# Turning the normed latents of a hybrid decoder layer by transposing DMAs in blocks 2 to 7

## Chip, cores and metric

One Trainium2 chip, all 8 cores. Each core computes one of the 8 sequences of the batch, with no exchange between cores. The metric is the device time of one execution in microseconds (us), taken from the slowest of the 8 cores.

## What is computed

A decoder layer: latent attention and retention side by side over one normed input, one output projection, then a SwiGLU feed-forward. Cut to what matters here:

```python
h = rmsnorm(x, pre_norm_mix) * (1 + sc1) + sh1
z = h @ w_in                                   # (S, 2208)
cq, ckv, kpe, rq, rk, rv, rg = split(z)        # 384, 256, 32, 256, 256, 512, 512
q = (rmsnorm(cq, q_a_norm) @ w_q_b)            # 8 heads of 64 + 32
kv = (rmsnorm(ckv, kv_a_norm) @ w_kv_b)        # keys and values, 8 heads of 64 + 64
...                                            # rope, causal softmax attention, retention
mix = concat([rmsnorm(o_attention), o_retention]) @ w_out
x = x + g1 * rmsnorm(mix, post_norm_mix)
...                                            # feed-forward with 2816 hidden columns
```

S is 4096 rows, D_MODEL 1024. The normed `cq` (384 columns) and `ckv` (256 columns) are the latents of this text.

## The kernel before

The sequence is cut into 8 blocks of 512 rows, and each block into 4 row tiles of 128. Row tiles are numbered 0 to 31. TensorE needs the contracted dimension on the partitions, so everything that enters a projection has to be turned from rows on partitions to columns on partitions.

The work has four stages. The opening loads weights and computes the modulation. Then blocks 0 and 1 are projected. Then comes attention, block after block (`attend`), as a list of items: an item is one 128x512 score matmul (`S`), its exponential on ScalarE (`E`) and its 4 value matmuls (`PV`). From block 5 on an item is a pair of these, with an exponential of 1024 columns. Between the items stands other work as filling: the input projection of later blocks, keys and values and queries, retention, and from block 5 the output projection. The last stage is the feed-forward (`ffn`).

The steps that the change and the prediction speak of, by the name in the program:

- `Z0`, `Z1` ... `Z4` of a row tile project the normed input: `Z0` gives the query latent (384 columns), `Z1` the key latent (256) and the shared rope key (32). ScalarE squares them, GpSimd makes the root, and `ZN` writes the normed latents as bf16 to `cqn0..3` and `ckn0..3`, one buffer for each row tile of a block.
- `L0`, `L1`, `L2` of a block turn them on TensorE by transposing matmuls against `identb`: `L0` turns `ckn` (8 matmuls), `L1` two thirds of `cqn` (8), `L2` the last third (4) and the rope key `kpn` (4). The result lies in PSUM as bf16; ScalarE copies `L0` to `ckT` and `L1` to `cqT[0:1024]`, VectorE copies `L2` to `cqT[1024:1536]` and `kpT`.
- `V` and `K` of a block (keys, values) read `ckT`; `QA`, `QB`, `QN` (queries) read `cqT`.
- `LO` on SP stores `kpT`, and for the blocks that can't be used at once also the turned latents, to DRAM: `ckT` of blocks 5 and 6, `cqT` of blocks 6 and 7 (`kdirect`, `qdirect`). `CL` and `CQ` load them again. `KP` loads the rope keys of a block, repeated for 8 heads, into `KT`.
- On SP stand too `RO` (stores a retention tile), `WL` (loads a piece of the output weight, two buffers in turn, each scaled by GpSimd before the next load may start), `G1L`, `YL`, `OL`, `OK` (loads for the output projection) and `QO` (16 small DMAs of rotated queries).

What sets the order: `make_plan` writes one list of steps. Each engine takes its own steps from it, and `turns` shifts each step by an entry of the table `MOVED` (engine, kind of step, one number for each step of that kind): negative is earlier. Engines work strictly in their order; a step that waits holds all steps behind it, and on SP that holds every DMA behind it. Buffers: one `ckT`, one `cqT`, so a block's latents can be turned only when the last reader (`K`, `QN`, or the store) of the block before is done. `Z0` and `Z1` of the next block's first row tile may write `cqn0` and `ckn0` only when these have been turned; ScalarE waits for that.

The feed-forward already uses a transposing DMA: `P2X` turns a normed tile of 128x1024 (`xn2b`) into `h2Ta` or `h2Tb` in one DMA issued by SP.

The waits of the parking steps before the change:

```python
elif kind == "CQ":
    s = a[0]
    sp.wait_ge(K.sem("cq_out"), 16 * K.qparked(8))
    if s:
        sp.wait_ge(*K.gone("QN", s - 1, 3))
    go(K.cqT, dr["cqT"][s], "cq_in")
```

Of the kernel before, what the change touches and what calls it, by code (L numbers as in the profile page):

```python
# [13 lines left out]
T = 4096  # L14
# [19 lines left out]
LOOK = 2  # L34


def bcast(v, dims):
# [62 lines left out]
    },  # L100
    "act": {
# [2157 lines left out]
```

## Time and profile before

| | |
|---|---|
| median of 3 runs | 1965.95 us (1962.86 to 1969.9) |
| the profiled execution | 1963.4 us |
| its span on the slowest core (core 5) | 1961.8 us |
| spans of the 8 cores | 1944.3 to 1961.8 us |
| mean granted TensorE clock of the cores | 0.988 to 0.993 |
| TensorE busy on core 5 | 1837.9 us, 94% |
| ScalarE, VectorE, GpSimd busy | 46%, 44%, 27% |

A row of the profile's lists names the line of the kernel, the engine (PE is TensorE, PEld its weight load, ACT ScalarE, DVE VectorE, POOL GpSimd, SPq the queue of SyncE), the operation, what it writes and reads (buffer numbers left out), how many there are, and their busy time and mean. A bracket `[5.83 <-DMA cqT<-cqT_scr]` is idle time of the engine just before the row and what ended it. Times are from the start of the span. Matmuls overlap, so what a matmul takes of TensorE's time is read from the distance of starts. The blocks' places on core 5, by the start of their first score matmul: block 2 at 318.8, block 3 at 428.5, block 4 at 535.8, block 5 at 654.6, block 6 at 768.9, and the feed-forward starts at 1023.9 us.

### The profile page before, as it was taken

The page shows a single profiled execution, that of the slowest core. Times are in us where ns is not written, and L with a number is a line of the kernel's source. Part 1 is how long each engine was busy: PE and PEld are TensorE (multiplying, and loading weights), DVE is VectorE, ACT ScalarE, POOL GpSimd, SP SyncE. Part 2 cuts the span into 40 slices and gives each one's busy share as a digit, 9 for nine tenths or more (in the row PEclk, how much of TensorE's full clock was granted, in tenths as well). Part 3 has the DMA queues.
Part 4 walks back from the last instruction along what each step waited for, and adds up shares of the span by engine and source line. Part 5 has one row for each costly group of instructions (what it writes and reads, how often), then busy time and mean ns, then how long its engine had stood idle before and what let it go on. Part 6 is the DMA issues. An engine that isn't in the chain of part 4 may idle for free.

```text
span 1961.8 us, 40963 instructions; the slowest of 8 cores (1944.3 to 1961.8 us)
## 1 busy us (share of the span) xinstructions
PE 1837.9 (94%) x13520; PEld 968.4 (49%) x13520; DVE 869.1 (44%) x1942; ACT 906.4 (46%) x1496; POOL 539.0 (27%) x875
## 2 busy tenths in 40 slices
PE   1779889999999899999999999999999999999998
PEld 1344555556565455565554444444444444444443
DVE  4477666786655656555456232122222212122121
ACT  2536477677777688888881221121212212121111
POOL 3264443433423233334333130201102020110202
PEclk9889999999999899999999999999999999999999
DMA  9876543231111633645889650131303112130202
GB/s 213 197 161 144 132 108 91 68 80 53 51 55 50 176 114 129 172 136 159 190 184 175 126 172 0 65 86 39 112 1 123 28 70 81 44 108 1 87 1 75
DMA packets 120113, 199.01 MB, mean 101 GB/s; under 512 B 38248, under 2 KB 69608, under 8 KB 119912
## 3 DMA queue, kind: packets, MB, share of 16 engines
q1 hardware_dynamic: 89384, 163.05, 26.7%
q0 software_dynamic: 30528, 33.36, 11.7%
q8 instruction: 117, 1.92, 0.4%
q14 instruction: 84, 0.69, 0.1%
HBM read 167.67 MB, written 50.53 MB: 111 GB/s over the span
## 4 chain that ended last, share of the span: by engine, by line
PE 84%; DMA 5%; ACT 3%; issue 2%; DVE 2%; SPq 1%; POOL 1%; another core or an unknown queue 0%; POOLq 0%; ACTq 0%; DVEq 0%
PE bank L883 83%; DMA W<-w 2%; PE bank L886 2%; ACT PT L1153 2%; SPq L1890 1%; ACT PS L1153 1%; DMA wof<-wout 1%; DMA cqT<-cqT_scr 1%; DMA xt<-x 1%; DVE rs L1340 0%; DVE KT L1351 0%; POOL qp L1695 0%; DMA kpT_scr<-kpT 0%; POOL lst L1695 0%
## 5 line engine op out<-in xcount | busy, mean ns | idle before, releaser
L883 PE MATMUL bank<-Q,KT 96*128 96x512 bf16 (+3 forms) x1152 | 355.3, 362 | 23.9 <-ACT PS L1153 15.7
L1153 ACT ACTIVATE PT<-bank 128x1024 bf16<-128x1024 f32 x318 | 309.4, 1022 | 59.3 <-PE bank L883 57.8
L1153 ACT ACTIVATE sgt<-bank 128x512 bf16<-128x512 f32 x176 | 105.2, 598 | 469.7 <-PE bank L883 469.7
L883 PE MATMUL bank<-Wd,h1T 128*128 128x512 bf16 x1408 | 305.2, 379 | 0.0
L1340 DVE TENSOR_TENSOR h1T<-bank,sgt 128x512 bf16<-128x512 f32 x176 | 121.6, 691 | 398.8 <-PE bank L883 394.3
L883 PE MATMUL bank<-W,hT 128*128 128x512 bf16 (+2 forms) x1280 | 274.9, 355 | 24.3 <-DMA W<-w 8.1
L1153 ACT ACTIVATE PS<-bank 128x512 bf16<-128x512 f32 x420 | 236.0, 599 | 83.7 <-PE bank L883 81.9
L883 PE MATMUL bank<-h2Ta,KT 128*128 128x512 bf16 x1024 | 222.6, 379 | 0.0
L883 PE MATMUL bank<-h2Tb,KT 128*128 128x512 bf16 x1024 | 221.7, 379 | 0.0
L883 PEld LDWEIGHTS bank<-Wd,h1T 128*128 128x128 bf16 x1408 | 137.7, 98 | 166.2
L883 PEld LDWEIGHTS bank<-W,hT 128*128 128x128 bf16 x1280 | 114.2, 99 | 110.9 <-issue 31.0
L1348 DVE SCALAR_TENSOR_TENSOR tt<-bank,dst,G2b 128x512 f32<-128x512 f32 x64 | 45.1, 746 | 268.7 <-POOL dst L1695 268.7
L1153 ACT ACTIVATE junk<-bank 128x512 bf16<-128x512 f32 x64 | 38.2, 597 | 269.0 <-PE bank L883 269.0
L1695 POOL TENSOR_TENSOR dst<-dst 128x1 f32<-128x1 f32 x32 | 6.2, 193 | 562.8 <-ACT junk L1153 562.8
L883 PEld LDWEIGHTS bank<-h2Tb,KT 128*128 128x128 bf16 x1024 | 100.2, 98 | 120.8
L883 PEld LDWEIGHTS bank<-h2Ta,KT 128*128 128x128 bf16 x1024 | 100.0, 98 | 119.9
L883 PEld LDWEIGHTS bank<-V,PT 128*128 128x128 bf16 x2544 | 118.1, 97 | 68.5 <-issue 1.1
L883 PEld LDWEIGHTS bank<-Q,KT 96*128 96x128 bf16 x1152 | 100.8, 98 | 98.3 <-issue 43.2
L883 PE MATMUL bank<-V,PT 128*128 128x65 bf16 x2544 | 128.7, 193 | 0.0
L883 PE MATMUL bank<-Wo,yT 128*128 128x512 bf16 x512 | 128.6, 379 | 0.1
L883 PEld LDWEIGHTS bank<-V,PS 128*128 128x128 bf16 x1680 | 100.1, 97 | 52.4 <-issue 2.3
L883 PE MATMUL bank<-V,PS 128*128 128x65 bf16 x1680 | 119.2, 193 | 0.6 <-ACT PS L1153 0.5
(190 smaller groups left out, 2240.7 us busy)
## 6 DMA issues: line engine op xcount, KB each, us to landing
xr<-x_scr SPq DMA_DIRECT2D x64, 512.0 KB, 3.9
ox<-x SPq DMA_DIRECT2D x32, 512.0 KB, 4.1
x_scr<-ox SPq DMA_DIRECT2D x32, 512.0 KB, 3.9
out<-xr SPq DMA_DIRECT2D x32, 512.0 KB, 2.9
xt<-x SPq DMA_DIRECT2D x28, 512.0 KB, 4.5
yg_scr<-yn SPq DMA_DIRECT2D x32, 256.0 KB, 2.1
wadb<-w_ada POOLq DMA_DIRECT2D x8, 1024.0 KB, 11.6
yg<-yg_scr SPq DMA_DIRECT2D x32, 256.0 KB, 3.8
```

The costliest lines, as they stand in the source:

```text
L883: return pe.matmul(out, lhsT=l, rhs=r, start=first, stop=final, **kw)
L886: return pe.transpose(out=out, in_=src, identity=K.identb)
L1153: return act.activation(out=out, in_=src, func=func, **kw)
L1340: return dve.tensor_tensor(out=out, in0=p, in1=q, op=op)
L1348: return dve.scalar_tensor_tensor(out=out, in0=p, scalar=s, in1=q, op0=op0, op1=op1)
L1695: return pool.tensor_tensor(out=out, in0=p, in1=q, op=op)
L1890: return sp.dma_start(out=out, in_=src).then_inc(K.sem(sem), 16)
```

## The change

For blocks 2 to 7 (`TURNED = 2`) `L0` and `L1` are gone, and `L2` only turns `kpn`. In their place SP gets `CK` (4 transposing DMAs `ckn` to `ckT`, 128x256 each) and `CT` (4 transposing DMAs `cqn` to `cqT`, 128x384 each). Who waited for the copies out of PSUM now waits for the DMAs. The table `MOVED` is new for most steps on all engines.

```diff
+TURNED = 2
...
 def latents(sb):
-    return [("L0", sb), ("L1", sb), ("L2", sb), ("LO", sb)]
+    return ([("CK", sb), ("CT", sb), ("L2", sb)] if sb >= TURNED else [("L0", sb), ("L1", sb), ("L2", sb)]) + [("LO", sb)]
...
+    def keys_turned(self, t):
+
+        return (self.sem("ck_turned"), 64 * (t - TURNED + 1)) if t >= TURNED else self.gone("L0", t)
+
+    def queries_turned(self, s):
+        return (self.sem("cq_turned"), 64 * (s - TURNED + 1)) if s >= TURNED else self.gone("L1", s)
...
             pe.wait_ge(*K.got("kpn", sb * 4 + 3))
-            for j in range(4):
-                tr(pb[:, j * 128:(j + 1) * 128], K.cqn[j][:, 256:384])
+            if sb < TURNED:
+                for j in range(4):
+                    tr(pb[:, j * 128:(j + 1) * 128], K.cqn[j][:, 256:384])
...
                 if K.kdirect(t):
-                    pe.wait_ge(*K.gone("L0", t))
+                    pe.wait_ge(*K.keys_turned(t))
...
                 if K.qdirect(s):
-                    pe.wait_ge(*K.gone("L1", s))
-                    pe.wait_ge(*K.gone("L2", s))
+                    pe.wait_ge(*K.queries_turned(s))
+                    if s < TURNED:
+                        pe.wait_ge(*K.gone("L2", s))
...
             if tb >= 4 and tb % 4 == 0:
-                act.wait_ge(*K.full("L1", tb // 4 - 1))
-                act.wait_ge(*K.full("L2", tb // 4 - 1))
+                if tb <= 4 * TURNED:
+                    act.wait_ge(*K.full("L1", tb // 4 - 1))
+                    act.wait_ge(*K.full("L2", tb // 4 - 1))
+                else:
+                    act.wait_ge(*K.queries_turned(tb // 4 - 1))
...
-            cp(K.cqT[:, 1024:1536], pb[:, 0:512])
+            if sb < TURNED:
+                cp(K.cqT[:, 1024:1536], pb[:, 0:512])
...
+        elif kind == "CK":
+            sb = a[0]
+            sp.wait_ge(*K.gone("Z1", sb * 4 + 3))
+            if K.kparked(sb):
+                sp.wait_ge(K.sem("ck_out"), 16 * K.kparked(sb))
+            if P.lasttenant[name] is not None:
+                sp.wait_ge(*K.gone("K", P.lasttenant[name], 3))
+            for j in range(4):
+                sp.dma_start_transpose(out=K.ckT.rearrange("p (c n) -> p c n", c=2)[:, :, j * 128:(j + 1) * 128],
+                                       in_=K.ckn[j]).then_inc(K.sem("ck_turned"), 16)
+        elif kind == "CT":
+            sb = a[0]
+            sp.wait_ge(*K.gone("Z0", sb * 4 + 3))
+            sp.wait_ge(K.sem("cq_out"), 16 * K.qparked(sb)) if not K.qdirect(sb - 1) else sp.wait_ge(*K.gone("QN", sb - 1, 3))
+            for j in range(4):
+                sp.dma_start_transpose(out=K.cqT.rearrange("p (c n) -> p c n", c=3)[:, :, j * 128:(j + 1) * 128],
+                                       in_=K.cqn[j]).then_inc(K.sem("cq_turned"), 16)
...
             if not K.kdirect(sb):
-                sp.wait_ge(*K.gone("L0", sb))
+                sp.wait_ge(*K.keys_turned(sb))
                 go(dr["ckT"][sb], K.ckT, "ck_out")
             if not K.qdirect(sb):
-                sp.wait_ge(*K.gone("L1", sb))
+                sp.wait_ge(*K.queries_turned(sb))
                 go(dr["cqT"][sb], K.cqT, "cq_out")
...
-        "QA": (0, -6, 8, 2, -8, -12, -4, -8),
+        "QA": (0, -6, 14, 4, -8, -8, -16, -8),
...
+        "CK": (4, 1, 2, 1, -2, 7),
+        "CT": (1, -1, 2, 1, 3, -2),
```

TensorE's list is the same up to the end of block 2's projection; in all it loses 120 matmuls (13,520 before), ScalarE 12 copies and VectorE 6, and SP issues 48 DMAs more. Two places where the order moves:

SP, between the store of retention tile 29 and the load of block 6's query latents (`cqT<-cqT_scr`, step `CQ`). `wof` are the pieces of the output weight (`WL`), `kpT_scr<-kpT` and `cqT_scr<-cqT` are `LO` of block 7, `KT<-kpT_scr` the repeated rope keys (`KP`). Before, from the eighth `wof` behind retention tile 30 on:

```order
L1890 DMA wof_177<-wout 128x512
L1890 DMA wof_176<-wout 128x512
L1890 DMA kpT_scr<-kpT 32x512
L1890 DMA cqT_scr<-cqT 128x1536
L1890 DMA yg_scr<-yn_111 128x512
L1890 DMA G1b<-g_scr 128x1024
L1890 DMA wof_177<-wout 128x512
L1890 DMA KT<-kpT_scr 32x8x512 x2
L1890 DMA wof_176<-wout 128x512
L1890 DMA cqT<-cqT_scr 128x1536
```

Now, from the third of block 7's four key transposes on:

```order
L1982 DMA_TRANSPOSE ckT<-ckn_147 128x2x128
L1982 DMA_TRANSPOSE ckT<-ckn_148 128x2x128
L1910 DMA wof_177<-wout 128x512
L1910 DMA wof_176<-wout 128x512
L1910 DMA kpT_scr<-kpT 32x512
L1910 DMA cqT_scr<-cqT 128x1536
L1910 DMA wof_177<-wout 128x512
L1910 DMA KT<-kpT_scr 32x8x512 x2
L1910 DMA wof_176<-wout 128x512
L1910 DMA cqT<-cqT_scr 128x1536
L1910 DMA yg_scr<-yn_111 128x512
L1910 DMA G1b<-g_scr 128x1024
```

The store of `kpT` and `cqT` stands two `wof` loads earlier, behind the seventh piece instead of the ninth, with the four key transposes of block 7 between the fifth and the sixth; the retention store `yg_scr` and `G1b` have moved behind the load of `cqT`.

TensorE, where block 6's first query projection (`QA`, `cqT,Wq`) stands. `Q_88` is read by scores of block 4, `Q_89` by scores of block 5. Before:

```order
L883 MATMUL bank<-V,PS_93 128x65 x4
L883 MATMUL bank<-V,PS_94 128x65 x4
L883 MATMUL bank<-V,PS_95 128x65 x4
L883 MATMUL bank<-Q_89,KT 128x512
L883 MATMUL bank<-trib,identb 128x128
L883 MATMUL bank<-Q_89,KT 128x384
L883 MATMUL bank<-trib,identb 128x128
L883 MATMUL bank<-Q_89,KT 128x128
L883 MATMUL bank<-trib,identb 128x128
L883 MATMUL bank<-Q_89,KT 128x512 x2
L883 MATMUL bank<-cqT,Wq 128x512 x3
```

Now:

```order
L893 MATMUL bank<-Q_88,KT 128x512
L893 MATMUL bank<-V,PS_94 128x65 x4
L893 MATMUL bank<-Q_88,KT 128x512
L893 MATMUL bank<-V,PS_95 128x65 x4
L893 MATMUL bank<-cqT,Wq 128x512 x3
L893 MATMUL bank<-Q_88,KT 128x512
L893 MATMUL bank<-V,PS_90 128x65 x4
L893 MATMUL bank<-Q_88,KT 128x512
L893 MATMUL bank<-V,PS_91 128x65 x4
L893 MATMUL bank<-cqT,Wq 128x512 x3
L893 MATMUL bank<-Q_88,KT 128x512
```

It stood after the first two items of block 5 and now stands after item 415, four before block 4's last (item 419): six attention items earlier.

## Rows read from the trace of the kernel before

**Rows 1.** Spans and granted TensorE clock of two of the cores.
```profile
core 0: 1951.0 us, clock 0.990
...
core 5: 1961.8 us, clock 0.988
```
**Rows 2.** Waits of TensorE on core 5: total us, times, longest.
```profile
PE bank L883 <- ACT PS L1153: 16.2, 40, 1.8
...
PE bank L883 <- DMA cqT<-cqT_scr: 5.8, 1, 5.8
```
**Rows 3.** Stretches: PE, PEld, DVE, ACT, POOL busy; clock; DMA share; GB/s.
```profile
250.00:450.00 200.00, 189.05 (x1755) 112.91 (x1752) 144.14 (x396) 140.26 (x279) 81.51 (x153) 1.00 0.31 83
450.00:650.00 200.00, 193.40 (x1993) 120.60 (x1992) 122.83 (x352) 156.39 (x306) 69.74 (x138) 1.00 0.20 61
...
650.00:660.00 10.00, 4.58 (x41) 2.58 (x40) 3.79 (x12) 4.96 (x8) 0.69 (x1) 0.76 0.65 125
660.00:670.00 10.00, 7.46 (x60) 3.84 (x61) 2.58 (x4) 4.61 (x5) 4.33 (x5) 0.73 1.02 308
```
**Rows 4.** TensorE in order of time, block 4's latents: start, us, what.
```profile
389.40 0.61 PE L886 MATMUL bank<-identb,ckn 128*128 128x128 bf16 x8
389.85 0.61 PE L886 MATMUL bank<-identb,cqn 128*128 128x128 bf16 x8
390.30 0.38 PE L883 MATMUL bank<-Q,KT 96*128 96x512 bf16 x1
...
390.64 0.39 PE L886 MATMUL bank<-identb,cqn 128*128 128x128 bf16 x4
390.96 0.40 PE L886 MATMUL bank<-identb,kpn 128*32 128x128 bf16 x4
```
**Rows 5.** TensorE in order of time: its longest idle beside the latents.
```profile
247.90 0.38 PE L883 MATMUL bank<-Q,KT 96*128 96x512 bf16 x1 [1.33 <-ACT PS L1153]
...
318.83 0.38 PE L883 MATMUL bank<-Q,KT 96*128 96x512 bf16 x1 [0.62 <-ACT PS L1153]
...
325.67 1.89 PE L883 MATMUL bank<-ckT,Wk 128*128 128x512 bf16 x8 [0.97 <-DVE kpT L1351]
```
**Rows 6.** ScalarE's copies of turned keys: busy, mean ns, idle before.
```profile
L1153 ACT ACTIVATE ckT<-bank 128x1024 bf16<-128x1024 bf16 x8 | 8.2, 1026 | 2.0 <-PE bank L886 2.0
```
**Rows 7.** The feed-forward's transposing DMAs: issue ns (min, median, max), landing.
```profile
L2098 SPq DMA_TRANSPOSE h2Tb<-xn2b x16: 1217/1221/1700, 1108.2 to 1754.8; - x16
...
DMA to landing us min/median/max: 3.0/3.1/5.9
```
**Rows 8.** The latents of block 3 in time, on ScalarE and on TensorE.
```profile
308.67 0.48 ACT L1153 ACTIVATE ckn<-bank,lst 128x256 bf16<-128x256 f32 x1
...
317.60 0.61 PE L886 MATMUL bank<-identb,ckn 128*128 128x128 bf16 x8
```
**Rows 9.** The chain that ended last, from the seventh load of Wo's pieces on.
```profile
637.68 2.77 DMA wof<-wout
...
641.80 4.14 DMA kpT_scr<-kpT
...
647.51 14.41 DMA cqT<-cqT_scr
```
**Rows 10.** TensorE in order of time around block 6's first query projection.
```profile
649.88 0.38 PE L883 MATMUL bank<-Q,KT 96*128 96x512 bf16 x1 [0.27 <-ACT PS L1153]
...
655.20 1.03 PE L883 MATMUL bank<-Q,KT 96*128 96x512 bf16 x2
662.06 1.44 PE L883 MATMUL bank<-cqT,Wq 128*128 128x512 bf16 x3 [5.83 <-DMA cqT<-cqT_scr]
```
**Rows 11.** Landing of rope-key loads: block 5's, alone; the two issued at 646.06 and 646.54.
```profile
DMA to landing us min/median/max: 7.5/7.5/7.5
...
DMA to landing us min/median/max: 9.0/11.4/13.8
```
**Rows 12.** Landing of cqT's DMAs after 600 us on core 0.
```profile
DMA to landing us min/median/max: 2.8/3.1/11.0
```

More of the change, by code:

```diff
@@ L325, in add @@
             self.tenant = key[0]
-        if kind in ("CL", "L0"):
+        if kind in ("CL", "L0", "CK"):
             self.lasttenant[name] = self.tenant
@@ L1218, in scalar_program @@
             if tb >= 4 and tb % 4 == 0:
-                act.wait_ge(*K.full("L0", tb // 4 - 1))
+                if tb <= 4 * TURNED:
+                    act.wait_ge(*K.full("L0", tb // 4 - 1))
+                else:
+                    act.wait_ge(*K.keys_turned(tb // 4 - 1))
             if tb >= 2:
@@ L1519, in vector_program @@
                 dve.wait_ge(K.sem("kp_out"), 16 * sb)
-                dve.wait_ge(K.sem("cq_out"), 16 * K.qparked(sb)) if not K.qdirect(sb - 1) else dve.wait_ge(*K.gone("QN", sb - 1, 3))
-            cp(K.cqT[:, 1024:1536], pb[:, 0:512])
+                if sb < TURNED:
+                    dve.wait_ge(*K.gone("QN", sb - 1, 3))
+            if sb < TURNED:
+                cp(K.cqT[:, 1024:1536], pb[:, 0:512])
             cp(K.kpT[0:32, :], pb[0:32, 512:1024]).then_inc(*K.tell_gone(*name))
@@ L2058, in sync_program @@
                 sp.wait_ge(*K.got("yn", 31))
-                sp.wait_ge(*K.full("L1", 7))
+                sp.wait_ge(*K.keys_turned(7))
+                sp.wait_ge(*K.queries_turned(7))
                 sp.wait_ge(*K.full("L2", 7))
```

228 rows, old and new, of the table MOVED are left out of this document.

## The prediction

> **What bounds the kernel now.** I read the cores first. All clocks are about 0.99, but the spans differ by 18 us; core 5 is the slowest and core 0 ends 11 us earlier [rows 1]. The time is that of the slowest core, so the sum below is made on core 5. Then the page's busy shares: TensorE 94%, no other engine half. The stretches show where it is less: it is busy for 189 of 200 us from 250 to 450 and for 193 of 200 from 450 to 650, with ScalarE at 140 and 156 [rows 3]. So in the part that the change touches TensorE is the bound with little slack, and ScalarE, which takes one exponential for each item, comes second. The one hole is from 650 to 670 us: TensorE is busy 4.6 and 7.5 us of 10, and the granted clock drops to 0.76 and 0.73 [rows 3]. The list of waits and the order of time name it: the first query projection of block 6 waits 5.83 us for the load of its parked latents [rows 2, 10]. The chain that ended last shows what stands behind that load. Up to 662 us it does not run through TensorE but through SP's queue: loads of the pieces of Wo, each released by GpSimd's scaling of an earlier piece, the store of kpT at 641.80, then the load of cqT, which needs 14.41 us because two repeated rope-key loads stand before it [rows 9]. On core 0 the same load lands in at most 11.0 us and TensorE does not wait at all [rows 12].
>
> **What goes from TensorE.** Block 4's rows give the price by the distance of starts: 8 `ckn` transposes from 389.40 to 389.85, 8 `cqn` from 389.85 to 390.30, 4 more from 390.64 to 390.96 [rows 4]. That is 0.45 + 0.45 + 0.32 = 1.22 us a block. The 4 `kpn` stay. Five blocks (2 to 6) lie where TensorE is the bound: 5 x 1.22 = -6.1 us. Block 7's 1.2 us lie inside the DMA chain above and give nothing by themselves.
>
> **What goes from ScalarE and VectorE.** Two copies of 1.03 us a block on ScalarE [rows 6], both 1024 columns, 12.4 us in six blocks, and a short one on VectorE. Most of this is cover that nobody waited for. But a copy that ScalarE takes between two exponentials delays the next score matmul, and three idle pieces beside the latents are of this kind: 1.33 and 0.62 us behind exponentials, 0.97 us behind VectorE's kpT copy, which queues after its cqT copy [rows 5]. I take all three away: -2.9 us. TensorE's other waits for ScalarE (16.2 us in 40 pieces, rows 2 count all) come from the exponentials and stay. The lower bound of this term is 0, if the new orders bring other waits of that size.
>
> **What is added.** 48 transposing DMAs, four of 128x256 and four of 128x384 a block, on SP. Nothing of that shape is in the trace. The nearest rows are the feed-forward's, 128x1024: 1.22 us of SP for an issue, 3.1 us to landing, at most 5.9 [rows 7]. A plain DMA takes 0.33 us of SP. So an issue costs between 0.33 and 1.22 us; with 2 and 3 column tiles instead of 8 I take 0.5 us, nearer the lower end, and 2.5 to 3 us to landing. Four of them then are done 1.5 + 3 = 4.5 us after the first is issued.
>
> Who waits for that? Block 3 is the tightest. Its `ckn` is written at 309.15 and TensorE turned it only at 317.60 [rows 8]: the latents lay ready for 8.5 us. SP has the query transposes first, so the keys land about 309 + 2 + 4.5 = 315.5; the value projection now comes at about 317.60 less the 1.2 us of block 2 and its 1.3 us of idle, plus 0.3 for `kpn`, near 315.5. Blocks 2, 5 and 6 have more room. I put the waits of all blocks at 0.5 us, with 0 as the lower bound; the upper is the second rival.
>
> The Trainium skill speaks against such a move: VectorE: DVE Perf Modes, The three transpose paths, gives 390 ns for a 128x128 transpose on TensorE and 1309 ns by DMA, and its rules say to use TensorE where the result may lie in PSUM. The trace does not charge either figure to the bound: TensorE gives 0.056 us of its time for each, and the DMA lies beside other work if it is issued early enough. By 1309 ns for each of a block's 20 tiles in sequence, a block's turning would take 26 us and the sum would be tens of us higher; that the feed-forward's 8 tiles land in 3.1 us [rows 7] contradicts it.
>
> **What is moved.** The order decides how much arrives, at the hole. Three changes there.
>
> (1) `Z4` of row tile 31, which releases the rope-key load of block 5 and with it SP's queue, stands two attention items later on TensorE, about 1.3 us: +1.3.
>
> (2) The store of kpT and cqT stands behind the seventh load of Wo's pieces instead of the ninth. The seventh issues at 637.68 [rows 9], so the store goes at about 638.1 instead of 641.80; block 7's four key transposes (2 us of SP) stand before it but fit in the wait for GpSimd. The store lands 4.1 us later, at 642.2, and the rope-key loads follow at 642.3. Alone in the queue one takes 7.5 us, to 649.8; the second of a pair lands 5.3 us behind the first (646.54 + 13.8 against 646.06 + 9.0) [rows 11], so at 655.1; then a piece of Wo and cqT, 1.6 us. The load lands at 656.7 instead of 661.92: -5.2. Moving G1b and the retention store behind it is part of this.
>
> (3) The query projection now stands before six attention items that ran ahead of the wait until now: from 649.88 to 656.23, where TensorE fell idle, 6.3 us of work [rows 10]. It is done after the wait now: +6.3.
>
> Together +1.3 - 5.2 + 6.3 = +2.4 us. TensorE reaches the projection at about 649.88 - 1.2 = 648.7, its latents land at 656.7 + 1.3 = 658, so I expect a wait of 8 to 9 us, longer than the 5.83 us of now, and the low clock again.
>
> **The sum.** -6.1 - 2.9 + 0.5 + 2.4 = -6.1 us against the profiled execution's 1963.4 us (span 1961.8): 1957.3. That execution is 2.6 us under the median of the three, 1965.95; from there it would be 1959.9. I forecast **1958 us**. About 0.3%, 5.9 us, is what a measurement of this kernel can tell from no change, so the forecast lies at its edge.
>
> **Rivals.**
>
> The hole closes. If the parked latents land before TensorE wants them, as on core 0 [rows 12], block 7's 1.2 us, the 5.8 us of wait and most of what the low clock costs (12.0 us of work at 0.75 of the clock in rows 3, some 3 us) come on top, and the +2.4 falls away: 1963.4 - 9.0 - 1.2 - 5.8 - 3 = 1944 on a core like 5. Other cores then decide and have less to gain, so 1949 for the slowest. Against it: the two rope-key loads still stand ahead, and the projection came 6 us earlier.
>
> The transposes cost by the instruction, not by the tile: **slower**. With 1.22 us of SP each, block 3's eight take until 308.8 + 7 x 1.22 = 317.3, and land at 320.4 to 323.2 with 3.1 to 5.9 us [rows 7], against a value projection at 315.5: 5 to 8 us of idle TensorE and a low clock behind it, 3 us more. Blocks 4 and 7 add 1 to 4 us each. That is +10 to +19 on the sum: 1967 to 1976, middle 1971. It decides from about 0.9 us for an issue together with 4 us to landing. For it: the issue of 1.22 us hardly varies in the 16 rows. Against it: those move four times as much, and plain DMAs need 0.33 us. The skill's 1309 ns for one 128x128 tile would lead to this case as well.
>
> The gain is used up in waits: no change. If the chain at the hole is 2 to 4 us longer than I reckon, because the transposes delay the pieces of Wo, or the 2.9 us return elsewhere, the gain is 2 to 4 us: 1962. That the change doesn't do what it says can be left out: 120 matmuls are gone from TensorE's list.
>
> **The numbers.** Forecast 0.45 (1954 to 1961), hole closed 0.17, used up 0.25, slower mechanism 0.13. The range 1949 to 1967 leaves out the upper part of the slower case and the best of the first rival. Faster by over 0.3% (under 1960): 0.40 + 0.17 = 0.57. Slower: 0.12. Within: 0.31.
>
> **What would show it.** TensorE's `cqn` and `ckn` transposes x24 and x16 instead of x96 and x64; ScalarE's copies x2 each; an issue of the new transposes near 0.5 us and a landing under 3 us; TensorE waiting 8 to 9 us for `cqT<-cqT_scr`, from about 640 us on, with a clock near 0.75 in these slices; the feed-forward starting 5 to 7 us before 1023.9 and unchanged in length. It is wrong if TensorE waits over 1 us for a transpose at a block's value or query projection, or if the wait at the hole is under 4 us.

## The result, and the profile after

The changed kernel is slower: 1985.85 us, the median of six runs, against 1969.57 us for six of the kernel before. The ratio is 1.0081, with a 95% interval of 1.0057 to 1.0104. One of the six runs fell in a slower state of the chip (2263.28 us), and no ratio in this text counts such runs. The forecast of 1958 us and its range up to 1967 us both missed, and so did the sign.

The slowest core of the profiled execution is core 0 with 1985.8 us; core 5, on which the sum was made, takes 1978.1 us against 1961.8 us, so 16.3 us more. All readings below are of core 5 unless another is named. The removed work is gone: the groups by line have 16 and 24 transposing matmuls left, where there were 64 and 96.

```profile
L896 PE MATMUL bank<-identb,cqn 128*128 128x128 bf16 x24 | 1.7, 219 | 0.0
...
L896 PE MATMUL bank<-identb,ckn 128*128 128x128 bf16 x16 | 1.2, 219 | 0.0
```

The new DMAs, from the view of the tiles `ckT` and `cqT` (issue on SP in ns: minimum, median, maximum; then the landing, counted from the start of the issue). The first pair is of `ckT`, the second of `cqT`:

```profile
L1982 SPq DMA_TRANSPOSE ckT<-ckn x24: 1153/1215/2307, 238.9 to 651.4; - x24
...
DMA to landing us min/median/max: 2.2/2.4/7.9
...
L1989 SPq DMA_TRANSPOSE cqT<-cqn x24: 1162/1230/2154, 232.4 to 626.5; - x24
...
DMA to landing us min/median/max: 2.3/3.0/12.4
```

At the median an issue takes 1.22 us for two column tiles and 1.23 for three, as for the feed-forward's eight [rows 7]. The 48 issues are some 60 us of SP where 24 were reckoned. The list of waits shows TensorE waiting for these DMAs and, as before, for the parked latents:

```profile
PE bank L893 <- DMA ckT<-ckn: 13.7, 3, 7.5
...
PE bank L893 <- DMA cqT<-cqT_scr: 3.4, 1, 3.4
```

In order of time, the three waits for keys are at the value projections of blocks 2, 3 and 7:

```profile
250.99 1.44 PE L893 MATMUL bank<-Wv,ckT 128*128 128x512 bf16 x3 [7.49 <-DMA ckT<-ckn]
...
328.68 1.01 PE L893 MATMUL bank<-Wv,ckT 128*128 128x512 bf16 x2 [2.95 <-DMA ckT<-ckn]
...
653.89 1.01 PE L893 MATMUL bank<-Wv,ckT 128*128 128x512 bf16 x2 [3.24 <-DMA ckT<-ckn]
```

The chain that ended last, from 236 to 251 us, shows what stands behind the longest: three query transposes, a load, the four key transposes one after another on SP, then the landing of the fourth, 7.11 us. On the eight cores block 2's wait is 6.9 to 8.6 us, block 3's 2.8 to 3.4:

```profile
235.20 1.30 SPq L1989
...
236.55 1.29 SPq L1989
...
238.06 0.65 SPq L1910
...
238.87 2.31 SPq L1982
...
241.22 1.21 SPq L1982
...
242.47 1.23 SPq L1982
...
243.74 7.11 DMA ckT<-ckn
...
250.99 10.52 PE bank L893 x42
```

One wait does not show under the DMA's name. ScalarE may write `cqn0` of block 7 only when block 6's query latents are turned, and these four DMAs stand behind 16 small loads of rotated queries, which hold SP for 13.14 us. ScalarE sat 5.22 us, with an exponential queued behind it, and TensorE 2.62 us:

```profile
568.98 0.49 ACT L1165 ACTIVATE cqn<-bank 128x384 bf16<-128x384 f32 x1 [5.22 <-DMA cqT<-cqn]
...
570.56 0.53 PE L893 MATMUL bank<-Q,KT 96*128 96x512 bf16 x1 [2.62 <-ACT PS L1165]
```

The stretches show the second part of the price, the clock (columns as in [rows 3]):

```profile
250.00:450.00 200.00, 185.27 (x1638) 108.31 (x1639) 135.90 (x375) 133.87 (x267) 77.27 (x147) 0.97 0.34 89
450.00:650.00 200.00, 191.10 (x1901) 117.95 (x1899) 117.71 (x342) 146.85 (x294) 66.81 (x133) 0.98 0.21 59
650.00:660.00 10.00, 6.64 (x44) 3.28 (x42) 3.78 (x14) 3.67 (x7) 4.84 (x10) 0.66 0.55 143
...
240.00:250.00 10.00, 2.78 (x34) 1.89 (x33) 3.40 (x12) 3.63 (x7) 2.21 (x4) 0.82 1.31 176
250.00:260.00 10.00, 9.01 (x36) 3.72 (x37) 3.81 (x6) 5.84 (x10) 0.00 (x0) 0.67 0.48 111
```

TensorE is busy for 185 of 200 us where it was 189 [rows 3], at a mean clock of 0.97 instead of 1.00. Behind block 2's wait it works 9.0 of 10 us, at 0.67 of the clock.

**Where the 16 us are.** For this table I aligned the matmuls of each trace with the program's order, and took the time from the start of one attention item's score matmul to that of another. Each number is the median over the six cores whose trace has every matmul record, so that one core's chance counts for little. The six cores do not agree equally well: before the change they span 67 to 70 us in the first row and 84 to 91 in the last, and less than 1 us in the others. The columns from e1 on are experiments, told below.

| us, item to item | before | after | e1 | e2 | e3 | e5 | e6 | e10 | e11 |
|---|---|---|---|---|---|---|---|---|---|
| 20 to 60 (block 2's latents) | 67.2 | 77.8 | 69.6 | 81.6 | 70.3 | 69.8 | 73.1 | 64.8 | 66.1 |
| 60 to 120 (block 3's) | 80.0 | 82.2 | 80.2 | 79.6 | 78.5 | 79.4 | 78.3 | 76.3 | 79.2 |
| 120 to 200 (blocks 4 and 5) | 87.7 | 86.0 | 91.5 | 87.2 | 86.0 | 91.5 | 86.0 | 86.0 | 87.8 |
| 200 to 280 | 71.7 | 72.3 | 71.9 | 71.3 | 72.2 | 72.0 | 72.3 | 72.2 | 71.7 |
| 280 to 320 (block 6's) | 34.0 | 37.9 | 39.5 | 37.1 | 32.9 | 38.9 | 36.7 | 33.1 | 34.0 |
| 320 to 360 | 33.4 | 33.1 | 32.9 | 33.5 | 33.1 | 32.9 | 33.1 | 33.1 | 33.4 |
| 360 to 450 (block 7's, parked loads) | 87.3 | 89.2 | 89.4 | 90.2 | 88.5 | 87.7 | 87.2 | 86.2 | 86.0 |

From item 450 to the feed-forward's second block it is 455.9 before and 457.0 after, and from there to the end 806.7 in both. So 10.6 us were lost at block 2, 2.2 at block 3 and 3.9 at block 6; blocks 4 and 5 gained 1.7. The 1.9 us at the parked loads are less than the cores differ by there, and are not shown to be a loss. On core 5, between 225 and 1030 us, TensorE's idle time rose from 34.5 to 46.9 us. Its busy time weighed with the clock that was missing, in slices of 5 us from 225 to 725 us, rose from 2.3 to 13.0 us. Against both stand 7.3 us of transposes less. That makes 15.8 of the 19.3 us that core 5 lost between item 20 and the feed-forward's second block; the rest I can't assign. The start, up to item 20, differs by chance from core to core (in the kernel before from 222.9 to 234.9 us).

### The profile page after: what moved, and what is told of

Its sections match the earlier page's. It is cut to its first block, busy times and chain, and to the rows that moved or that the text cites. A ratio compares the mean times of both kernels' runs of the same rounds, so it can differ in the third digit from the quotient of the medians.

```text
span 1985.8 us, 40499 instructions; the slowest of 8 cores (1965.2 to 1985.8 us)
## 1 busy us (share of the span) xinstructions
PE 1831.7 (92%) x13184; PEld 968.1 (49%) x13400; DVE 865.8 (44%) x1936; ACT 898.3 (45%) x1484; POOL 540.5 (27%) x875
## 3 DMA queue, kind: packets, MB, share of 16 engines
q0 software_dynamic: 30528, 33.36, 11.3%
## 4 chain that ended last, share of the span: by engine, by line
PE 78%; DMA 7%; SPq 5%; ACT 4%; issue 3%; POOL 2%; DVE 1%; another core or an unknown queue 0%; POOLq 0%; ACTq 0%; DVEq 0%
PE bank L893 77%; SPq L1910 3%; ACT PT L1165 2%; DMA waf<-w_ada 2%; PE bank L896 1%; DMA xt<-x 1%; DMA bb<-b_ada 1%; SPq L1989 1%; SPq L1982 1%; DMA cqT<-cqT_scr 1%; ACT PS L1165 1%; DMA ckT<-ckn 1%; DMA wof<-wout 1%; POOL qp L1715 1%; DVE rs L1358 1%
## 5 line engine op out<-in xcount | busy, mean ns | idle before, releaser
L893 PE MATMUL bank<-W,hT 128*128 128x512 bf16 (+2 forms) x1227 | 269.6, 359 | 26.1 <-DMA W<-w 8.9
L1165 ACT ACTIVATE junk<-bank 128x512 bf16<-128x512 f32 x64 | 38.2, 597 | 267.6 <-PE bank L893 267.6
L893 PE MATMUL bank<-Wo,yT 128*128 128x512 bf16 x457 | 118.2, 379 | 3.1 <-ACT PT L1165 0.2
```

The costliest lines, as they stand in the source:

```text
L893: return pe.matmul(out, lhsT=l, rhs=r, start=first, stop=final, **kw)
L1165: return act.activation(out=out, in_=src, func=func, **kw)
```

## The experiments

The theories: **the DMAs** (issued in series at 1.2 us each, they are late, and TensorE and ScalarE wait) and **the order** (the new positions of the other steps cost the time). Each experiment ran beside the kernel before on the same chip; ratios are against that.

**e1, the new order with TensorE's transposes.** The changed kernel with `TURNED = 8`; `L0` and `L1` of blocks 2 to 7 stand directly ahead of `L2`, each in a bank that leaves all others as they are; all other steps keep their order on every engine.

```diff
-TURNED = 2
+TURNED = 8
...
-        "L0": (0, -6),
-        "L1": (0, -6),
+        "L0": (0, -6, -2, -8, 0, 0, -4, -27),
+        "L1": (0, -6, -2, -8, 0, 0, -4, -27),
```

> The changed kernel's order of all steps, but blocks 2 to 7 turned on TensorE again (their two steps directly ahead of the rope key's, copies by ScalarE behind the exponential of the score before). Theory 'the DMAs': what costs is the transposing DMA by the instruction, 1.22 us of SP each, in series, and the waits of TensorE behind them; so without them TensorE has no wait of over 1 us at the first value projections of blocks 2, 3 and 7, and the time is 1963 to 1975 us, 10 us or more under the changed kernel's 1986. Theory 'the order': the new order of steps costs the time by itself (six items now behind block 6's query projection, the value projections later); then it stays at 1980 to 1990.

1979.64 us, ratio 1.0057 (1.0038 to 1.0076): above what "the DMAs" gave, at the edge of what "the order" gave. The table tells more. At blocks 2 and 3 the turning by TensorE is back near the kernel before: 69.6 and 80.2 us against 77.8 and 82.2. But blocks 4 to 6 lost time where I had put the steps. The trace shows TensorE waiting for a bank that VectorE had yet to empty, in front of block 6's:

```profile
543.63 0.61 PE L897 MATMUL bank<-identb,ckn 128*128 128x128 bf16 x8 [2.63 <-DVE Q L1370]
```

**e5, the same, spread out.** The keys' turning one item earlier, the queries' behind it, block 6's between items 283 and 287.

```diff
+L0
 S
 PV
-L0
 L1
 L2
```

> As the first experiment (the new order of all steps, blocks 2 to 7 turned on TensorE), but the turning is spread as in the kernel before: keys one item ahead, then queries, each copy of ScalarE behind its own exponential, block 6's between items 283 and 287. The first experiment lost 3.2, 2.4 and 6.0 us against the changed kernel just at the latents of blocks 4, 5 and 6. If that was its placement, these are now under 1.5 us each and the time is 1964 to 1973 us: the new order by itself costs nothing or little. If the new order itself costs the 11 us, it stays at 1976 to 1982.

1975.39 us, ratio 1.0063 (1.0041 to 1.0084). No better against its own runs of before. Blocks 2 and 3 are again near the kernel before (69.8 and 79.4), blocks 4 to 6 are not (91.5 and 38.9), and the wait for the bank is still there, 2.67 us. Two placements were tried, and both lose there; that the new order, laid out without these steps, has no good place for them is likely but not shown. Up to item 120 the new order with TensorE's transposes takes 2 to 3 us more than the kernel before, against 12.8 us more with the DMAs. Beyond, e1 and e5 can't tell the order from my placement.

**e2, the old order with the DMAs.** All engines as in the kernel before; `CK` and `CT` on SP behind the same steps as in the changed kernel.

```diff
-TensorE, ScalarE: L0, L1 of blocks 2 to 7
+SP: CK, CT of blocks 2 to 7
```

> The order of the kernel before on TensorE, ScalarE, VectorE and GpSimd, with the transposing DMAs, which stand on SP behind the same steps as in the changed kernel. 'The DMAs': the value projections of blocks 2 and 3 now stand an item or more nearer to the latents, so the waits are as long as in the changed kernel or longer, 8 to 12 us at block 2 and 3 to 8 at block 3; 1985 to 2000 us. 'The order': with the old order the time is back at 1965 to 1975.

1988.35 us, ratio 1.0096 (1.0077 to 1.0115). The loss comes with the DMAs and without the new order. The first value projection of block 2 waits 10.9 to 13.0 us here (6.9 to 8.6 in the changed kernel), and the stretch takes 81.6 us: the new order was already the better one for late latents.

```profile
247.58 1.01 PE L897 MATMUL bank<-Wv,ckT 128*128 128x512 bf16 x2 [10.91 <-DMA ckT<-ckn]
```

**e3, one DMA for each latent.** Twelve DMAs do the work of 48, and no step moves.

```diff
-            for j in range(4):
-                sp.dma_start_transpose(out=K.ckT.rearrange("p (c n) -> p c n", c=2)[:, :, j * 128:(j + 1) * 128],
-                                       in_=K.ckn[j]).then_inc(K.sem("ck_turned"), 16)
+            sp.dma_start_transpose(out=K.ckT.rearrange("p (c n) -> p c n", c=8),
+                                   in_=K.ckall).then_inc(K.sem("ck_turned"), 16)
...
-                x = mm(ps, K.wk_[:, c * 512 + p * 128:c * 512 + (p + 1) * 128], K.ckT[:, c * 512:(c + 1) * 512], c == 0, c == 1)
+                x = mm(ps, K.wk_[:, c * 512 + p * 128:c * 512 + (p + 1) * 128], K.ckT.rearrange("p (j m) -> p j m", j=4)[:, :, c * 128:(c + 1) * 128], c == 0, c == 1)
```

> The changed kernel, but the four normed key latents of a block lie in one tile and are turned by one DMA of 128x1024, the query latents by one of 128x1536 (12 DMAs in place of 48). 'By the instruction': an issue takes about 1.2 us whatever the size, so a block's latents are turned with 2.5 to 3.5 us of SP in place of 9.9; the first value projection of block 2 waits 2 to 4 us in place of 7.5, those of blocks 3 and 7 under 1 us; 1966 to 1976 us. 'By the tile': one DMA takes as long as the four it replaces, SP is held as before and the waits stay; 1982 to 1988.

1968.53 us, ratio 0.9994 (0.9982 to 1.0005): the loss in time is gone. This is the run that decides, since order and work are those of the changed kernel. Not every stretch is back: block 2's is still 3 us over the kernel before, made up for at blocks 3 to 6. At the median the issue of four times the tiles takes as long, or little longer (`ckT` 128x1024, `cqT` 128x1536):

```profile
L1983 SPq DMA_TRANSPOSE ckT<-ckn x6: 1226/1271/3813, 235.9 to 629.6; - x6
...
L1989 SPq DMA_TRANSPOSE cqT<-cqn x6: 1442/1506/3400, 231.8 to 601.3; - x6
```

The maxima, 3.8 and 3.4 us, are block 2's, next to a load that e12 below deals with; there the two issues together hold SP for 7.2 us, where the eight took 11.3. Block 2's wait is 0.7 us on core 5 and up to 4.0 us on others; from 240 to 260 us TensorE is at full clock and busy 17.7 us, where it was 11.8.

**e6, keys first.** SP's list in blocks 2 and 3:

```diff
+CK 2
 CT 2
 CS 3
-CK 2
...
+CK 3
 CT 3
-CK 3
```

> The changed kernel with one move on SP in blocks 2 and 3: the four key transposes stand ahead of the four query transposes. 'By the instruction': the value projection no longer pays for four issues of 1.2 to 1.4 us that it does not need. Its wait falls from 7.5 to 1 to 3 us at block 2 and from 2.9 us to nothing at block 3; the query projections, which stand 7 to 9 us later, do not wait. 1974 to 1979 us against 1985.9. Rival: the transposes land late because the engines are full with the load of w_ada, in whatever order they are issued; the wait at block 2 stays over 5 us and the time over 1982.

1973.86 us, ratio 1.0052 (1.0036 to 1.0068). Block 2's value projection no longer waits, but its first query projection does, 3.3 to 4.9 us, which the expectation had excluded:

```profile
247.47 1.86 PE L894 MATMUL bank<-cqT,Wq 128*128 128x512 bf16 x4 [4.19 <-DMA cqT<-cqn]
```

The stretch falls from 77.8 to 73.1 us: the order of issue is 4.7 us of the 10.6 us lost there. At block 3 it is the whole loss: no core waits over 1.2 us for the keys any more, and the stretch falls from 82.2 to 78.3 us, under the kernel before.

**e12, what the landing is late for.** The two loads of `w_ada` next to block 2's latents fetch an eighth of their rows, so what this kernel leaves out is seven eighths of two pieces of the modulation's weights. It was profiled in one execution.

```diff
+            n = 1 if i in (5, 6) else 8
-            pool.dma_start(out=K.wadb[i % 2].rearrange("p (c n) -> p c n", c=8),
+            pool.dma_start(out=K.wadb[i % 2].rearrange("p (c n) -> p c n", c=8)[:, 0:n, :],
```

> The changed kernel, where the two loads of w_ada that GpSimd issues next to block 2's latents fetch an eighth of their rows (chunks 9 and 10 of the modulation are computed from stale rows for the rest). In the changed kernel block 2's key transposes take 7.1 to 7.9 us to land, block 4's and 5's 2.3 us. If the two 1 MB loads are what they queue behind, they now land in 2.3 to 3.5 us and the wait at block 2's value projection falls from 7.5 to 2.5 to 4 us. If the landing is slow for another reason (the eight transposes on each other), both stay.

Block 2's key transposes, the view of `ckT` from 225 to 262 us, in e12 and then in the changed kernel:

```profile
L1983 SPq DMA_TRANSPOSE ckT<-ckn x4: 1172/1210/1218, 243.2 to 247.0; - x4
...
DMA to landing us min/median/max: 2.5/2.9/3.4
```

```profile
L1982 SPq DMA_TRANSPOSE ckT<-ckn x4: 1211/1222/2307, 238.9 to 243.7; - x4
...
DMA to landing us min/median/max: 7.1/7.3/7.9
```

The wait falls from 7.49 to 2.37 us (2.4 to 3.1 on the others), the stretch to 73.0 us. So the loss at block 2 has two parts of like size: four issues ahead that the keys did not need (e6: 4.7 us of stretch), and two 1 MB loads under way at the same time (e12: 4.8 us). Each includes what the clock adds. No run has both changes, so that they add up to the 10.6 us is not shown.

**e4 and e8, the loads of the parked latents in the kernel before.** In e4 `CQ` of block 6 stands directly behind the store that it waits for, in e8 `CL` of block 6 too.

```diff
 LO 7
+CQ 6
+CL 6 (e8)
 RO 31
 G1L
 WL 11
 KP 7
 KP 6
 WL 12
-CQ 6
...
 OK 1
-CL 6 (e8)
 WL 13
```

> The kernel before, with one move on SP: the load of block 6's parked query latents stands directly behind the store that it waits for, ahead of the retention store, G1b, a piece of Wo and the two rope-key loads. If the 5.8 us wait of TensorE comes from the loads ahead of it, the wait falls below 1 us and the clock stays at 1.00 there; the slowest core gains 6 to 9 us: 1960 to 1964 us against 1969.6, ratio 0.995 to 0.997. Rival: what stands behind it on SP (Wo pieces, rope keys) is then late and TensorE waits the same time elsewhere; ratio 0.999 to 1.001.

> The kernel before with both loads of block 6's parked latents directly behind block 7's store. The fourth experiment moved only the queries' load and gained nothing: TensorE's wait went on to the value projection of block 6, which waits for the parked keys (up to 4.3 us). If that is the whole story, the stretch from item 360 to item 450 takes 81 to 84 us on the median core in place of 87.3, and the time is 1960 to 1965 us (0.995 to 0.998). Rival: the load of the keys, which waits for block 7's last key projection, holds SP and the wait is somewhere else again: 0.999 or more.

Ratios 0.9991 (0.9978 to 1.0005) and 1.0008 (0.9996 to 1.002): nothing. Twice the rival was right. In e4 the wait for the queries is gone and the value projection of block 6 waits for the keys (on five of the eight cores, 1.8 to 4.3 us); in e8 both are gone and the output projection waits (1.7 to 7.4 us) for GpSimd's scaling of Wo's pieces, whose loads now come later. The first row is e4's, the second e8's:

```profile
672.97 0.59 PE L884 MATMUL bank<-Wv,ckT 128*128 128x512 bf16 x2 [2.84 <-DMA ckT<-ckT_scr]
```

```profile
685.00 3.57 PE L884 MATMUL bank<-Wo,yT 128*128 128x512 bf16 x8 [7.39 <-POOL Wo L1699]
```

From item 360 to 450 they take 87.0 and 91.8 us, the kernel before 87.3. The hole at 660 us is not one late load: with these moves the next load on SP's list was late in its turn. That the list as a whole is too slow there is how I read it; no run took loads out of it there.

**e7, one DMA each, keys first and both loads early.**

```diff
 LO 7
+CQ 6
+CL 6
 WL 9
 KP 7
 KP 6
 WL 10
-CQ 6
...
 OK 0
-CL 6
 OK 1
```

> One transposing DMA for each latent (third experiment), keys ahead of queries in blocks 2 and 3, and on SP the loads of block 6's parked queries and keys directly behind the store of block 7's, ahead of pieces of Wo and the two rope-key loads. The third experiment still waited 2 to 7 us for the parked queries on every core. Expected: that wait and the one at block 6's value projection under 1 us, block 2's under 1.5 us, the median core 4 to 8 us faster than in the third experiment: 1957 to 1963 us, ratio 0.993 to 0.997. Rival: as in the fourth experiment, the wait only moves (pieces of Wo, rope keys or the output projection's loads late): ratio 0.999 to 1.001.

Ratio 1.0009 (0.9988 to 1.0031). Block 2's stretch is down to 67.4 us, but the last one takes 91.2, with TensorE waiting 1.4 to 4.9 us for the scaling of Wo's pieces: as in e8, the wait only moved.

**e9, one DMA each and keys first.**

```diff
+CK 2
 CT 2
 CS 3
-CK 2
...
+CK 3
 CT 3
-CK 3
```

> The third experiment (one transposing DMA for each latent) with keys ahead of queries in blocks 2 and 3, and nothing else moved. The stretch from item 20 to item 60 takes 67 to 68 us on the median core (70.3 in the third, 67.2 in the kernel before), the others as in the third: 1964 to 1967 us, ratio 0.997 to 1.000. It shows what the turning by DMA is worth when its issues are no longer in the way: the 6.1 us that TensorE is spared, less what is lost elsewhere. If the full 6.1 us came through the ratio would be 0.996 to 0.997.

1966.56 us, ratio 0.9987 (0.9977 to 0.9997). The time is as expected, the stretch to item 60 is not: 69.5 us in place of 67 to 68, where e7, with the same list up to there, took 67.4. On the way ScalarE's wait for an input tile stands out, 9.46 us on core 3, and TensorE's 6.82 us behind it:

```profile
279.00 1.06 ACT L1168 ACTIVATE xn<-xt 128x1024 bf16<-128x1024 f32 x1 [9.46 <-DMA xt<-x]
...
281.27 0.59 PE L896 MATMUL bank<-Q,KT 96*128 96x512 bf16 x1 [6.82 <-ACT PS L1168]
```

**e10 and e11, these input loads earlier.** e10 is e9, e11 the kernel before, each with this edit:

```diff
                     go(K.q[s % 2][64 + 16 * i:80 + 16 * i, h * 512:(h + 1) * 512], K.qp[i][h * 16:(h + 1) * 16, :], f"q_in{s % 2}")
+                    if s in (2, 3) and (i, h) == (1, 3):
+                        tb = 10 + 4 * s
+                        tile, landed, _ = K.rows(tb)
+                        sp.wait_ge(*K.got("xn", tb - 2))
+                        sp.dma_start(out=tile, in_=dr["x"][tb * 128:(tb + 1) * 128, :]).then_inc(landed, 16)
```

> As the ninth, and the loads of input row tiles 18 and 22 are issued by SP between the twelfth and the thirteenth of the 16 small loads of rotated queries of blocks 2 and 3, no longer behind the sixteenth. TensorE's waits at items 42 (1.3 to 4.2 us) and 93 (1.4 to 3.2 us) end behind ScalarE, which waits for these rows. If SP's series of short issues is what delays them, both fall under 0.7 us and the time is 3 to 5 us under the ninth's, ratio 0.994 to 0.997. Rival: rows land no earlier, since GpSimd or VectorE are late next; no difference to the ninth.

> The kernel before with the same two loads of input rows moved, nothing else: tells what of the tenth's gain belongs to the transposing DMAs. Its waits behind these rows are 0.8 to 4.6 us at item 41 and up to 1.4 us at item 94; 1 to 3 us are to be had, ratio 0.998 to 1.000.

e10: 1960.61 us, ratio 0.9968 (0.9955 to 0.998). e11: 1964.58 us, 0.998 (0.9969 to 0.9991). e10 is faster than both kernels of this case. On core 3 of e9 the 16 small loads hold SP for 13.67 us in a row, and the input row stood behind them; on core 3 of e10 it goes after the twelfth, and ScalarE waits 2.91 us for it where it waited 9.46:

```profile
253.30 9.71 SPq L1913 DMA_DIRECT2D Q<-qp  x12
263.11 1.35 SPq L2046 DMA_DIRECT2D xt<-x  x1
264.51 2.66 SPq L1913 DMA_DIRECT2D Q<-qp  x4
```

Not all of it came as expected: on core 5 ScalarE still waits 4.95 us and TensorE 2.31 at item 42, where 0.7 was the bound. From item 20 to item 360 e10 takes 365.5 us and e11 372.2, and e10 is the shorter on every core. With its DMAs no longer in the way, the change as a whole, transposes by DMA, copies saved and new order together, is worth 6.7 us there, and 4.0 us in the medians. What each of the three has of it no run separates.

## Why the prediction was wrong

**The step that failed: the price of an issue.** The prediction bounded it by 0.33 us (plain DMA) and 1.22 us (the feed-forward's transposing DMA [rows 7]), and took 0.5 "nearer the lower end", because the new ones have 2 and 3 column tiles instead of 8. It measured 1.22 and 1.23 us; the size made no difference up to 8 tiles. The lower bound was the price of one kind of plain DMA only: in the same trace the 128 small loads of rotated queries hold SP for 0.57 us at the median. The row of the same kind of instruction was the right one, and the prediction itself noted, as an argument for its rival, that it hardly varies. The second rival, "by the instruction, not by the tile", had that mechanism, and was given a chance of 0.13, too little.

**The waits for the new transposes, +0.5 us.** The stretches of blocks 2, 3 and 6 lost 10.6, 2.2 and 3.9 us. The rival, at 1967 to 1976 us, was too low as well. Like the sum it took block 3 for the tightest and gave block 2 more room. At block 3 TensorE's wait was 2.95 us, where the rival said 5 to 8. At block 2 the landing of 2.5 to 3 us was wrong: 7.1 to 7.9 us, beside two loads of `w_ada` that the kernel before has at the same place. That a row's landing holds only for the traffic around it was not asked.

**Who waits.** The prediction asked for TensorE alone. At block 6 it was ScalarE, which may not overwrite `cqn0`, behind SP's 16 small loads: a release, not an input, was late.

**The clock.** The sum has no term for it behind a new wait; only the rivals priced it, at 3 us. Each of the new waits of 2.6 us or more was followed by a stretch below full clock, and on core 5 that added 10.7 us of work, nearly as much as the 12.4 us of idle time.

**What goes from TensorE, -6.1 us.** Blocks 4 and 5, where no wait stands in between, gained 1.7 us of the 2.4 us reckoned. That bears out the size of the term where it could show. From e11 to e10 all that was to go, this term and the idle pieces, with the new order, is worth 6.7 us up to item 360, where the two terms had 9.0.

**The three idle pieces, -2.9 us.** The longest, 1.33 us, went on every core, and others came, as 1.78 us at item 93 behind an input row and the 2.62 us behind `cqn0`. TensorE's waits for ScalarE's exponentials sum to 16.2 us on core 5 as before [rows 2]. The term's lower bound, 0, was right.

**The hole, +2.4 us.** The stretch lost 1.9 us on the median core and 1.2 on core 5, neither clear of the spread of the cores. From the end of `Z4` of row tile 31 to block 6's first query projection took 43.5 us before (618.56 to 662.06) and takes 38.2 us now (633.71 to 671.87): 5.3 us less, where the prediction had the load 5.2 us earlier. The wait there is 3.45 us and not 8 to 9, since TensorE arrives late itself, after 3.24 us at the value projection of block 7.

**The first rival's hole** did not close. Before the change four of the eight cores waited for block 6's queries (3.8 to 5.8 us) and the others under 1.2; now all eight wait, 1.6 to 5.3 us. And e4 and e8 show why closing it was worth less than the 5.8 us and more that it priced: behind one late load stood the next.

**The Trainium skill's rule.** In this case four DMAs a latent lost 16 us to TensorE's transposes, and one a latent drew level. The Trainium skill, VectorE: DVE Perf Modes, advises TensorE for a 128x128 transpose where the result may lie in PSUM (Rules for kernel authors), and gives 1309 ns for a 128x128 tile by DMA (The three transpose paths). The prediction read that as a price by the tile and set it aside, since eight tiles land in 3.1 us. Taken as a price of the instruction it is near the 1.22 us of these traces, at two tiles as at eight. With few DMAs the rule does not decide here, where TensorE is the bound: e10 beats the kernel before and e11, though its new order has a part in that which is not separated.

## What to carry to other kernels

Price an instruction on a queue by the instruction until a row shows otherwise: take the row of the same kind and not a plain DMA's. Put four transposes into one by laying the tiles side by side. Before work is moved to a DMA, list what else the DMA engines carry at that moment, and every step that waits for its end, those that only want the source buffer back among them. When one of several late loads is pulled ahead, ask which is late next; if moving loads only changes who waits, try fewer or cheaper ones; no run here did that for the parked loads.

## What the runs showed of the hardware

At the median a transposing DMA holds SP for 1.22 us with 2 or 8 column tiles of 128x128 and 1.23 with 3; in e3's layout it is 1.27 with 8 and 1.51 with 12. Beside two 1 MB loads on GpSimd's queue it can be longer: the first of block 2's key transposes held SP for 2.31 us, and e3's single one for 3.81 (2.5 to 3.9 on the eight cores).

Away from such loads the one of 2 tiles lands 2.3 to 2.4 us after the start of its issue (block 6's keys). Beside them it takes 7.1 to 7.9 us on core 5 and 4.9 to 9.2 on the eight cores, and 2.5 to 3.4 on core 5 when they are cut to an eighth (e12). One that moves four times as much is no later there (7.5 us in e3), so the lateness goes with the loads beside it and not with the transpose's size.

The granted clock in the slices of 5 us behind the idle pieces of 7.5, 2.6 and 3.2 us reads 0.50 to 0.84: all or part of the slice at 1.2 GHz, the rest at 2.4.
